# One instruction block for attention and scan, with the last attention projections laid among the first scan tiles

**Trace summary.** How to read it: one execution, slowest core, us unless ns; L and a number is a source line. 1 busy time by engine, 2 the same in 40 slices (tenths; PEclk the granted TensorE clock), 3 DMA queues, 4 the chain that set the end, 5 groups by cost and what they waited for, 6 DMA issues and landing times. The chain is left out here.

```text
span 2107.7 us, 38741 instructions
## 1 busy us (share of the span) xinstructions
PE 2026.5 (96%) x13385; PEld 1873.6 (89%) x13385; DVE 1615.4 (77%) x2831; ACT 1147.7 (54%) x2464; POOL 452.6 (21%) x457
## 2 busy tenths in 40 slices
PE   5999999999999999999999969999978999998999
PEld 4999999999999999999999959999966888876887
DVE  6778886797888778898986566665548889895774
ACT  6446655564666546447665465555537665643220
POOL 1000000000000000027000033443425777772000
PEclk9999999999999999999999969999998999999999
DMA  6344443343344433433454376565475576656442
GB/s 123 112 136 149 149 146 118 135 136 121 124 149 149 142 118 133 136 109 118 152 177 153 115 177 167 149 160 151 133 217 160 171 203 198 189 172 236 142 166 85
DMA packets 361919, 315.10 MB, mean 149 GB/s; under 512 B 75921, under 2 KB 323889, under 8 KB 361745
## 3 DMA queue, kind: packets, MB, share of 16 engines
q1 hardware_dynamic: 359649, 312.00, 48.6%
q10 hardware_dynamic: 2112, 1.05, 0.2%
HBM read 223.20 MB, written 89.93 MB: 149 GB/s over the span
## 5 line engine op out<-in xcount | busy, mean ns | idle before, releaser
L1103 PE MATMUL x_ps<-hh,wh 128*128 128x352 f32 x1008 | 328.4, 326 | 7.2 <-DVE hl L859 5.5
L1105 PE MATMUL x_ps<-hh,wl 128*128 128x352 f32 x1008 | 324.5, 322 | 0.0
L1104 PE MATMUL x_ps<-hl,wh 128*128 128x352 f32 x1008 | 324.1, 322 | 0.0
L586 ACT ACTIVATE wh<-w_raw 128x512 fp32r<-128x512 f32 x336 | 210.2, 627 | 141.0 <-PE z_ps L1105 80.9
L835 DVE TENSOR_TENSOR wl<-ws,wh 128x512 fp32r<-128x512 f32 x252 | 171.3, 689 | 105.5 <-ACT wh L586 105.2
L835 DVE TENSOR_TENSOR wl<-w_raw,wh 128x512 fp32r<-128x512 f32 x336 | 229.5, 683 | 5.2 <-ACT wh L586 0.2
L615 ACT ACTIVATE arena<-x_ps 128x352 f32<-128x352 f32 x252 | 117.0, 464 | 208.5 <-PE x_ps L1105 208.3
L1103 PE MATMUL z_ps<-hh,wh 128*128 128x352 f32 x672 | 219.2, 326 | 1.7 <-DVE hl L859 1.7
L1105 PE MATMUL z_ps<-hh,wl 128*128 128x352 f32 x672 | 215.7, 321 | 0.0
L1104 PE MATMUL z_ps<-hl,wh 128*128 128x352 f32 x672 | 215.4, 321 | 0.0
L1103 PEld LDWEIGHTS x_ps<-hh,wh 128*128 128x128 f32 x1008 | 189.8, 188 | 17.7 <-issue 17.7
(11 more groups left out here) (300 smaller groups left out, 5387.1 us busy)
## 6 DMA issues: line engine op xcount, KB each, us to landing
w_raw<-in_w_in_dram SPq DMA_DIRECT2D x84, 1024.0 KB, 5.2
proj<-row SPq DMA_DIRECT2D x84, 704.0 KB, 3.2
arena<-acs_dram SPq DMA_DIRECT2D x16, 1024.0 KB
arena<-proj SPq DMA_DIRECT2D x8, 1280.0 KB, 8.1
s_feat<-proj SPq DMA_DIRECT2D x8, 1280.0 KB, 10.3
arena<-proj SPq DMA_DIRECT2D x16, 512.0 KB, 4.0
a_gate<-proj SPq DMA_DIRECT2D x8, 1024.0 KB, 7.8
branch_rows<-a_gate SPq DMA_DIRECT2D x64, 128.0 KB, 4.6
```

The costliest lines, as they stand in the source:

```text
L586: act.activation(wh[:, j], left(n, j), ACT.Copy).then_inc(whi_ready, 1)
L1103: pe.matmul(out, wh[:, j, k], hh[:, j, k], start=first and k == 0, stop=False, skip_group_check=more)
L1104: pe.matmul(out, wh[:, j, k], hl[:, j, k], start=False, stop=False, skip_group_check=more)
L1105: mm = pe.matmul(out, wl[:, j, k], hh[:, j, k], start=False, stop=k == 3, skip_group_check=more)
```

**Timings so far.**

| | before |
|---|---|
| median of three runs | 2107.93 us |
| time of the profiled execution | 2109.51 us |
| its span in the trace | 2107.7 us |
| mean granted TensorE clock | 0.981 |
| TensorE (PE) busy | 2026.5 us, 96% |
| VectorE (DVE) busy | 1615.4 us, 77% |
| ScalarE (ACT) busy | 1147.7 us, 54% |
| GpSimd (POOL) busy | 452.6 us, 21% |

**Reference program.**

```python
h = rmsnorm(x, norm_w)
q, k, v, z_a, xbc, z_b, dt_raw, g_a, g_b = jnp.split(h @ w_in, ...)
attn = swa_prompt(q, k, v, rel_table, sinks)          # window of two 64-token chunks
xs, bm, cm = jnp.split(causal_conv(xbc, ...), ...)
y, h_last = ssd_scan(xs, dt, a, bm, cm, h0)           # state carried from chunk to chunk
y = rmsnorm((y + d_skip * xs) * silu(z_b), ssd_norm_w)
o_a = (attn * silu(z_a)) @ w_o_attn
o_b = y @ w_o_ssd
x = x + (sigmoid(g_a) * o_a + sigmoid(g_b) * o_b) @ w_out
```

**Modification.** Both stages share one block. The scan's instructions now follow attention's on every engine without a meeting point, so waits on attention's semaphores (`T`) guard the memory that the scan takes over. The four last projection pieces, their gate multiplications and their stores are handed over in `io.tail` and issued among the scan's first tiles. In the scan's step 1, `run(0, 0, 0)` stands behind both groups' `core`, and `means` with the second group's updates ahead of six of the `low_w`. The first feature load is cut in two, there are seven raw weight buffers in place of six, and buffers are declared in another order.

```diff
-        block = ctx.enter_context(nc.Block())
+        io.together = ExitStack()
+        block = io.block = io.together.enter_context(nc.Block())
+        io.attended, io.tail = S, Arrays()
...
+            sp.wait_ge(S["at_ready"], NKV * TILES)
+            later = io.proj[T_XBC + KT:T_DT, :, 0:P].rearrange("t p n -> p t n")
+            sp.dma_start(arena(io, "s_feat0", "t n", t=20)[:, KT:20, :], later).then_inc(io.sems["s_feat_in0"], 16)
             sp.dma_start(arena(io, "s_tables"), io.dt_tables[:, 0:4 * (TILES + 1) * NH])\
...
             steps(pe, step)
-            for m in (TILES + 1, TILES + 2):
-                for second in range(2):
-                    project(m, m % 4, second, range(4))
+            io.tail.project = project
...
-            for q in range(4):
+            sp.wait_ge(T["scores"], NKV * (TILES + 1))
+            sp.wait_ge(T["qt_ready"], TILES + 1)
+            sp.wait_ge(T["k_win_ready"], TILES + 1)
+            load_w(0)
+            sp.wait_ge(T["stored_cache"], 16 * 4)
+            sp.wait_ge(T["pv_ready"], NKV * (TILES + 1))
+            sp.wait_ge(T["ko_ready"], 2)
+            load_feat(1, 1)
+            sp.wait_ge(io.branch_out[0][0], io.branch_out[0][1])
+            for q in range(1, 4):
                 load_w(q)
-            load_feat(1, 1)
-            for q in range(4, RAWS):
+            io.tail.store_part(TILES + 1, 1, 0)
+            load_acs(1)
+            io.tail.store_part(TILES + 1, 1, 1)
+            io.tail.store_part(TILES + 2, 2, 0)
+            load_feat(2, 0)
+            io.tail.store_part(TILES + 2, 2, 1)
+            load_acs(2)
+            sp.wait_ge(io.branch_out[1][0], io.branch_out[1][1])
+            for q in range(4, KT):
                 load_w(q)
...
             def first_step():
-                for q in range(4):
-                    high_w(q)
                 first_decays(1, 1, 0)
                 rows_of_gb(1, 1)
                 first_decays(1, 1, 1)
-                for stored, count in io.branch_out:
-                    act.wait_ge(stored, count)
-                high(0, 0, 0)
-                high(0, 0, 1)
                 decays_into(1, 1)
-                for q in range(4, KT):
+                act.wait_ge(io.branch_out[0][0], io.branch_out[0][1])
+                squared(0, 0)
+                squared(0, 1)
+                act.wait_ge(T["proj_done"], 32)
+                high_w(0)
+                high_w(1)
+                high_part(0, 0, 0)
+                high_part(0, 0, 1)
+                for q in range(2, KT):
                     high_w(q)
...
             def first_step():
                 first_group(0, 0)
-                low_w(0)
+                io.tail.branches(TILES + 2, 2, 0)
                 inter(0, 0, 1)
                 update(0, 1)
                 skipped(0, 0, 1)
                 times_dt(1, 1, 0)
-                for q in range(1, 4):
-                    low_w(q)
                 masked(1, 1)
                 mixed(1, 1, 0)
+                io.tail.branches(TILES + 2, 2, 1)
                 times_dt(1, 1, 1)
                 mixed(1, 1, 1)
                 square_sums(0)
                 first_group(1, 1)
-                for q in range(4, KT):
+                low_w(0)
+                low_w(1)
+                means(0)
+                inter(1, 1, 1)
+                update(1, 1)
+                skipped(1, 1, 1)
+                for q in range(2, KT):
                     low_w(q)
...
+            pe.wait_ge(T["scored"], NKV * (TILES + 1))
             products(0, 0)
+            io.tail.project(TILES + 1, 1, 0, range(4))
             x_rows(0, 0, 0)
             x_rows(0, 0, 1)
+            io.tail.project(TILES + 1, 1, 1, range(4))
...
                 core(m, slot, 0)
+                if isinstance(m, int) and m == 0:
+                    io.tail.project(TILES + 2, 2, 0, range(4))
                 if has_prev(m, 2):
                     turn_out(m - 2, slot, 0)
-                prev(run, 0, 0)
+                if has_prev(m, 2):
+                    prev(run, 0, 0)
                 if has_prev(m):
                     squares(m - 1)
                 core(m, slot, 1)
                 if has_next(m):
                     products(m + 1, 1 - slot)
+                if isinstance(m, int) and m == 1:
+                    prev(run, 0, 0)
                 if has_next(m):
                     x_rows(m + 1, 1 - slot, 0)
+                if isinstance(m, int) and m == 0:
+                    io.tail.project(TILES + 2, 2, 1, range(4))
                 prev(run, 0, 1)
```

More of the change, by code:

```diff
@@ L1297, in attend @@
         at = sb("at", [P, 4, P])
-        at_hi = [sb(f"at_hi{i}", [P, KT, n], F32R) for i, n in enumerate((WIDE, PAIR))]
-        at_lo = [sb(f"at_lo{i}", [P, KT, n], F32R) for i, n in enumerate((WIDE, PAIR))]
-        gate = [sb(f"gate{i}", [P, KT, n]) for i, n in enumerate((WIDE, PAIR))]
         q_stat = sb("q_stat", [P, 2, NH])
+        first, second = ([sb(f"at_hi{i}", [P, KT, n], F32R), sb(f"at_lo{i}", [P, KT, n], F32R), sb(f"gate{i}", [P, KT, n])]
+                         for i, n in enumerate((WIDE, PAIR)))
+        at_hi, at_lo, gate = ([a, b] for a, b in zip(first, second))
         ident = arena(io, "ident")
@@ L1513, in _ @@
             sp.wait_ge(S["at_ready"], NKV * (TILES + 1))
-            sp.dma_start(arena(io, "s_feat0", "t n", t=20), io.proj[T_XBC:T_DT, :, 0:P].rearrange("t p n -> p t n"))\
+            sp.dma_start(arena(io, "s_feat0", "t n", t=20)[:, 0:KT, :],
+                         io.proj[T_XBC:T_XBC + KT, :, 0:P].rearrange("t p n -> p t n"))\
                 .then_inc(io.sems["s_feat_in0"], 16)
@@ L1528, in _ @@
             sp.dma_start(io.new_k_prompt, k_rows[:, :, :]).then_inc(S["stored_cache"], 16)
-            for m in (TILES + 1, TILES + 2):
-                for second in range(2):
-                    store_part(m, m % 4, second)
-            sp.wait_ge(S["stored_cache"], 16 * 4)
             sp.wait_ge(S["stored_keys"], 16)
             sp.wait_ge(S["stored_values"], 16)
+            io.tail.store_part = store_part
             io.branch_out = [(branch_out[0], 16 * (12 + 8 * 3)), (branch_out[1], 16 * 8 * 4)]
@@ L1809, in _ @@
             branches(TILES, 0, 1)
-            for m in (TILES + 1, TILES + 2):
-                for second in range(2):
-                    branches(m, m % 4, second)
+            io.tail.branches = branches
         @block.tensor
@@ L1991, in scan_states @@
         feat = [arena(io, "s_feat0", "t n", t=NX), sb("feat", [P, NX, P])[:, :, :]]
-        gate_t = sb("gate_t", [P, 2, KT, P])
-        branch = sb("branch", [P, KT, P])
         acs_b = arena(io, "s_acs_b", "h n", h=NH)
@@ L2003, in scan_states @@
         y_sum = sb("y_sum", [P, G, P])
+        stat = sb("stat", [P, 2, 2, G])
+        half = sb("half", [P, G])
+        ones = sb("ones", [P, 1])
+        tri = sb("tri", [P, P])
+        branch = sb("branch", [P, KT, P])
+        gate_t = sb("gate_t", [P, 2, KT, P])
         work = sb("work", [P, 3, D])
-        yx, yg, y_sq = (work[:, i, :] for i in range(3))
-        final = work[:, 0:2, :].rearrange("p a (h n) -> p (a h) n", h=2)
         y_hi = sb("y_hi", [P, 2, KT, P], F32R)
@@ L2009, in scan_states @@
         rows = sb("rows", [P, 3, D])
+        yx, yg, y_sq = (work[:, i, :] for i in range(3))
+        final = work[:, 0:2, :].rearrange("p a (h n) -> p (a h) n", h=2)
         branches = [rows[:, 0, :].rearrange("p (k n) -> p k n", k=KT), branch[:, :, :]]
         both = rows[:, 1:3, :]
-        raw = [arena(io, "s_w_raw"), branch[:, :, :].rearrange("p k n -> p (k n)")] + [rows[:, i, :] for i in range(3)]
-        raw.append(gate_t[:, 1, :, :].rearrange("p k n -> p (k n)"))
+        raw = [arena(io, "s_w_raw"), branch[:, :, :].rearrange("p k n -> p (k n)")]
+        raw += [gate_t[:, i, :, :].rearrange("p k n -> p (k n)") for i in (1, 0)] + [rows[:, i, :] for i in range(3)]
         RAWS = len(raw)
@@ L2018, in scan_states @@
         d_col, norm_w = arena(io, "s_d"), arena(io, "s_norm")
[L2019 to L2022, removed]
         ident = arena(io, "ident")
@@ L2048, in scan_states @@
         merged_out = [sem("merged_out0"), sem("merged_out1")]
-        block = ctx.enter_context(nc.Block())
+        block = io.block
+        T = io.attended
         def steps(eng, step):
@@ L2110, in load_w @@
                              io.w_o_ssd[q * P:(q + 1) * P, :]).then_inc(w_loaded[q % RAWS], 16)
-            for q in range(4):
-                load_w(q)
-            load_feat(1, 1)
-            for q in range(4, RAWS):
+            sp.wait_ge(T["scores"], NKV * (TILES + 1))
[8 more added lines that the diff above has]
+            for q in range(1, 4):
+                load_w(q)
+            io.tail.store_part(TILES + 1, 1, 0)
[7 more added lines that the diff above has]
+            for q in range(4, KT):
                 load_w(q)
+            sp.wait_ge(S["w_lo_ready"], 4)
             load_g(0, 0)
[L2118 to L2122, removed]
```

(43 more changed lines are left out.)

**Estimate beforehand.** TensorE was taken to bound the kernel as a whole, but short chains between engines the scan's opening. 23.0 us filled, less 7.5 and 5.0 given back, made 10.5 us of gain: 2097.4 us, range 2090 to 2106.

**Outcome.** The edit hardly moved the run time (+0.21%).

The changed kernel takes 2112.73 us, the median of nine runs (2109.78 to 2115.02), beside 2108.77 us for the kernel before on the same chip (2106.42 to 2110.01). The ratio is 1.0021, with a 95% interval of 1.0012 to 1.0030: slower by about 0.2%, where 10.5 us less had been forecast. The profiled execution took 2111.33 us, its span is 2109.6 us and its mean granted TensorE clock 0.981; before these were 2109.51, 2107.7 and 0.981.

What follows compares the result with a forecast made beforehand.

Steps and rivals of the forecast that it cites:

- the wait for the state: At the scan's opening, no projection covers the state's load any more; TensorE should stand from about 1531 to 1538: 7.5 us.
- the later weights: Scan weights load later; six low halves, 1.28 us each, stand in a row ahead of the second projection piece: 5 us.
- The ceiling of 23 us: Four back-to-back projection pieces ending attention, 1530.47 to 1553.23 us, laid into the scan's opening chains: at most 23 us gained.
- Which all later work inherits, since TensorE is full there: From the scan's second projection piece on, TensorE stays full, so all later work keeps the 10.5 us gain.
- The slower way that was named: Standstill at 1531 drops the clock, three 5.7 us pieces take twice as long, near 2114 us; slower by over 0.2%: 0.09.

**Why the prediction was wrong.**

**The main cause: TensorE stood as long around the border after the change as before it, 20.4 us beside 20.3, as four new standstills took the place of those that the projection pieces filled; two side effects of moved memory and code then cost 2.3 and 1.9 us.** From attention's last value matmul to the third scan tile's first `core`, where TensorE is full, it took 81.5 us before and 80.5 after, a difference within the spread of its traces (80.7 and 81.5 before, 79.8 to 81.1 after). With the scan's buffers put back on their old alignment and ScalarE's instruction load moved away from the closing chain, the changed kernel took 1.0003 of the time before (0.9994 to 1.0012), where as changed it took 1.0021 (1.0012 to 1.0030): the two side effects account for the measured loss, and the overlap as written is worth nothing measurable.

**The forecast's sum, term by term.** It took 23.0 us of filled gaps, less 7.5 for the wait for the state and 5.0 for the later weights, and so 10.5 us of gain. The step that failed is the second subtraction, together with a wait that was put at nothing: there were 20.3 us of standstills to fill, of which the state's wait gave back 5.43, a wait for a store of attention's keys 4.06, and the two standstills behind the pieces 5.76 and 4.80. That leaves nothing. TensorE's busy time was 1.1 us less, while the lower of its two clock levels was granted there for 17.1 us and not for 20.5.

**The ceiling of 23 us was taken from the pieces and not from the gaps, but that alone is a small error.** Filling gaps can give back no more than the gaps, 20.3 us, and what the lower clock cost on top. The miss lies in the new standstills.

**The wait for the state at the opening was rightly seen and somewhat over-sized.** The forecast had TensorE stand from about 1531 to 1538 us, 7.5 us; it stood for 5.43. But taking it away was not worth its length: with the first piece laid ahead of the state's transposes (and the stores of the last keys and values moved up) 0.91 us of it was left, and the time up to the third tile's `core` shrank by 0.9 us, as a later wait grew from 5.76 to 9.42 us.

**The forecast missed what the pieces had covered: the loads of the scan.** A standstill of 4.06 us in front of the second `x_rows` was not foreseen. About 2000 packets of 4 bytes, half of them at one in 9 ns, hold up a 128 KB store, which takes 10.6 us; the queue waits for that store before it loads the second tile's features, and what the decays are made of is asked for behind them. With the small loads moved into attention and nothing else changed, the store took 3.4 us, the wait fell to 0.85 us, the time from attention's last value matmul to the third tile's `core` shrank from 80.5 to 76.5 us, and the kernel took 1.0004 of the time before (0.9995 to 1.0013) instead of 1.0021.

**The give-back by the later weights was the right step, and 5.0 us was too small: TensorE stood for 10.6 us behind the pieces.** The forecast saw low halves in a row ahead of the second projection piece. That happened: the last one starts at 1599.65 us and the piece at 1601.03. The 4.80 us stand ahead of the first projection piece, which waits for the fourth low half. Before, four of the eight (6.4 us) were made early, three of them while ScalarE waited for a load (5.45 us) and made the second tile's decays; now all eight (12.0 us) come behind the fourth piece. The 5.76 us end with the second tile's state. On ScalarE, the squares and two high halves of the weights stand ahead of the high half of `y`, which starts 9.2 us after ScalarE has taken the second tile's products and not 3.9; GpSimd waits for it and does its low half ahead of the next decay and state. With GpSimd's order turned round, the state came 1.7 us earlier and the time from attention's last value matmul to the third tile's `core` fell from 80.5 to 78.8 us. ScalarE could not have made the high halves much earlier in this code: it waits until the last of the four pieces is done with the memory, at about 1575.5 us, and starts their first high half at 1576.5. VectorE could have made the first two low halves earlier: it waited for the state from 1580.40 to 1583.89 us, and their high halves were done by 1578.7. Apart from GpSimd's order this chain is read from the rows and the waits in the code, and not shown by a run: neither a kernel with memory of their own for the weights nor another order on VectorE was tried.

**"Which all later work inherits, since TensorE is full there" did not hold either.** A tile of the scan takes 19.90 us before and 20.06 after. The buffers `y_hi` and `y_lo` of its projection had moved by 608 bytes, to 32 past a multiple of 64, and a matmul step took 234 instead of 231 ns. Putting the buffers back in the changed kernel gave 231 ns, and moving them by the same 608 bytes in the kernel before gave 234. The Trainium skill, "SBUF — State Buffer", section "Operand start alignment", asks only for a start at a multiple of the element's size, and says that this is about legality and that its runs timed nothing; these traces have the time that it leaves open. At the scan's end, a store's issue took 1.89 us in place of 0.42, while an 8192-byte load of ScalarE's instructions passed; with 48 met waits put ahead, it took 0.42 again, and the closing chain 33.01 instead of 34.85 us.

**The slower way that was named, a fallen clock that doubles three pieces, began as described and did not go on.** The clock did fall behind the new standstill at the opening: the lower level was granted from 1535.3 us for 3.4 us. It met the state's transposes and the first products, and was back when the first piece began at 1538.67. From 1548.9 it was granted for another 3.4 us, and nine matmuls of the second piece took 0.41 or 0.42 instead of 0.28 us. That piece took 6.9 us; none doubled. The time named for that way, 2114 us, is near the measured one for another reason.

What stays open: the order that put both groups' `core` ahead of the first projection piece in the second step was not undone alone, so its share isn't known. Nor was the best of the variants, with the small loads early and the first piece ahead of the transposes (75.8 us from attention's last value matmul to the third tile's `core`, 5.7 less than before, and 0.9993 of the time before), run with both side effects removed as well. So whether an overlap of this kind pays when its waits are seen to isn't shown.

**What to carry to other kernels.**

When a block of work is spread into idle places, measure the idle time that it is to fill, and list the waits that the block covers now and will no longer cover: here the other engines and the queue had brought in the next stage's loads and split half of its weights, and the block kept the memory which those weights need. Afterwards compare the standing, not the time at which the next stage gets going: here its second tile came 10 us earlier and nothing was gained. Before counting a gain as inherited, compare the period of the later stage and its closing chain in the two traces, since moved buffers and a changed code length can cost 2 us each in code that nobody touched. Loads of many tiny packets belong well ahead of a border between stages, not in front of a store that others wait for.

**What the runs showed of the hardware.**

- One of the three 128x512 matmuls of the scan's projection is 5 ns longer (394 against 389 ns, median), and the step between two 3 ns longer, when `y_hi`, `y_lo` and `rows` start 32 bytes past a multiple of 64 rather than on a multiple of 1024. Of its operands only `y_hi` and `y_lo` had moved, whose 128x128 parts TensorE loads as weights, and yet those weight loads kept 188 ns and the matmuls grew. Which of the buffers counts, and which offsets, wasn't separated.
- Some 2000 packets of 4 bytes took about 11 us, the second thousand at one in about 9 ns while the DMA engines were busy for 6%, and delayed a 128 KB store behind them from 3.4 to 10.6 us to landing. Issued during attention they cost nothing that the trace shows: its last 110.8 us stayed as long.
- A load of 8192 bytes of instructions can hold an engine: 1.89 to 2.16 us for an issue that otherwise takes 0.42, in seven traces of seven. The Trainium skill, "Runtime: NRT & Kernel Launch", section "Instruction fetch mechanics", calls this refill mostly hidden. These traces disagree for this one place, and there it stood in the chain to the next stage.
